# First modulation of a two-layer decoder by halves of the model dimension, with three half units ahead

## The chip, the core and the metric

One core of a Trainium2 chip runs the whole program. The metric is device time in microseconds, the median of three runs. Engines: TensorE (PE; weight loads PEld), VectorE (DVE), ScalarE (ACT), GpSimd (POOL), and SyncE (SP), which issues transfers; POOL issues transfers too.

## The reference

```python
c_act = jax.nn.silu(c)
for i in range(2):
    mod = c_act @ ada_w[i] + ada_b[i]                       # 1024 -> 6 x 1024
    sh1, sc1, g1, sh2, sc2, g2 = jnp.split(mod[:, None, :], 6, axis=-1)
    h = rms_norm(x, norm_mix[i]) * (1.0 + sc1) + sh1
    y = dilated_attention(h, ...) if i == 0 else hgrn2_mixer(h, ...)
    x = x + g1 * y
    h = rms_norm(x, norm_ffn[i]) * (1.0 + sc2) + sh2
    x = x + g2 * swiglu(h, w1, w3, w2)
```

x is 256 tokens of 1024 channels in float32. Attention has 8 heads of 128 in each of three dilation groups, and q and k are normalised per head ahead of the scores.

## The kernel before

**Units.** All dense weights stream through TensorE in 126 units of 128 x 2048 floats: SP loads a unit into a ring of six buffers (`raw`, L291 to L303), ScalarE rounds it into `whi` (`round_unit`, L835; L833 is its helper), VectorE writes the rest into `wlo` (`split_unit`, L1171), and TensorE does three products for each of two tiles of 128 tokens: hi by hi, hi by lo, lo by hi (`unit`, L441), 24 matmuls of 512 columns. `pe_unit` counts finished units and frees the buffers. Units 0 to 35 are the attention's q, k, v weights, nine for each of four pairs of heads; in units 0 to 7 of a pair two successive units hold the upper and lower half of the model dimension for one chunk of 512 columns, unit 8 has all of it for 256 columns.

**Activations.** The normalised x is transposed (`norm_t`, L473), multiplied and shifted by the modulation ("affine": `norm_affine`, L1253, on VectorE for channels 0 to 511, `norm_round`, L872, on ScalarE for the others), rounded to `hT_hi`, and the rest goes to `hT_lo` (`norm_rest`, L1263).

**Modulation.** For each block of 1024 columns of ada_w, VectorE adds eight transfers of 512 KB, each multiplied by a column of silu(c), into `acc` (`ada_op`, L1179), whose first row the bias was loaded into; TensorE then adds over partitions by multiplying with ones (`reduce_task`, L505), and VectorE takes the result (`ada_evac`, L1205; `scale_gain`, L1224). Blocks 0 and 1 are shift and scale of layer 0. They pass through eight buffers that overlie other tiles (`first_w`, L146); POOL issues their transfers (L346), and each sum is two halves of 512 columns (L1196). Later blocks use two buffers (`ada_w`, L351). `ada_done` (L1627) says how many sums are done by unit m, `tasks_at` (L1617) which reduction follows which unit.

**Order at the start.** SP loads x, seven small loads of rows (c among them), five for the table of the position bias, then unit 0, which waits for the first eight sums (L293). VectorE (L1303 to L1332) clears `acc`, takes the columns, does the 16 sums with the two normalisations between them, splits unit 0, then affine and rest. TensorE (L523 to L532) transposes the rows, forms the table, transposes x, reduces blocks 0 and 1, and `first_units` (L484) does units 0 and 1 tile by tile. From then on each engine runs a loop over units (`qkv_extra`): square, reduce, rsqrt and normalise of a finished q/k chunk (`qk_square` L904, `qk_reduce` L1334, `qk_normalise` L1341), its transposes (`qk_transposes`, L548), and attention of the pair before.

Of the kernel before, what the change touches and what calls it, by code (L numbers as in the profile page):

```python
# [13 lines left out]
P = 128  # L14
# [18 lines left out]
PREFETCH = 3  # L33
# [6 lines left out]
ADA_BLOCKS = 6 * D // ADA_COLS  # L40
ADA_FFN0 = 8 * KC
# [50 lines left out]
def hybrid_trunk(nc, a, out):  # L92
    TABLE = 2 * P + P - 1
    GH = NG * HEADS
    with ExitStack() as ctx:
# [23 lines left out]
        rows = sb("rows", [64, P])  # L119
        cols = sb("cols", [P, 64])  # L120
# [25 lines left out]
        first_w = [part(at, [ADA_COLS]) for at in (0, 1024, 2048, 5120, 6144, 7168, 8192, 11264)]  # L146
# [38 lines left out]

        def hidT(v, n):
            return v[:, 2 * (n % 4):2 * (n % 4) + 2, :]
# [5 lines left out]
        first_in = [sem(f"first_in{i}") for i in range(FIRST)]  # L193
        bias_in = [sem(f"bias_in{i}") for i in range(2)]
        names = """x_in rows_in masks_in rel_in tab_out out_done
            rounded split pe_unit
            pool_setup
            cols_t cols_s cact_s lbd_s lb_s
            ada_used ada_half ada_red ada_ev adab_in0 adab_in1 ada_zero
# [16 lines left out]
        def pieces(m):  # L216

            if m < M_OUT0:
                pr, j = divmod(m, QU)
                w = a["attn_w_qkv"][0]  # L220
# [59 lines left out]
        def _(sp):  # L280
            sp.dma_start(x[:], a["x"][0].rearrange("(t p) d -> p t d", p=P)).then_inc(s["x_in"], 16)
            for n, (name, r0, nr) in enumerate(ROWS):
                src = a[name].rearrange(ROW_AP[name], d=P)
                sp.dma_start(rows[r0:r0 + nr, :], src).then_inc(s["rows_in"], 16)
            for g in range(NG):
                sp.wait_ge(s["pool_setup"], 4)
                sp.dma_start(rel3[g * BUCKETS:(g + 1) * BUCKETS, g * HEADS:(g + 1) * HEADS],
                             a["rel_bias"][:, g * HEADS:(g + 1) * HEADS]).then_inc(s["rel_in"], 16)
            sp.dma_start(rel3[NG * BUCKETS:, :], a["mask_rows"]).then_inc(s["rel_in"], 16)
            sp.dma_start(tabw, a["distance_table"]).then_inc(s["rel_in"], 16)  # L290
            for m in range(UNITS):  # L291
                if m == 0:
                    sp.wait_ge(s["ada_used"], KC)  # L293
                if PREFETCH <= m < RAW:
                    sp.wait_ge(s["split"], m - PREFETCH + 1)
                if m >= RAW:
                    sp.wait_ge(s["pe_unit"], m - RAW + 1)
                if m == M_FFN0 + 8:
                    sp.wait_ge(s["att_nm"], 2 * HEADS)
                    sp.dma_start(levels, a["pair_masks"][:, P:]).then_inc(s["masks_in"], 16)  # L300
                for src, nk, c0, n in pieces(m):
                    slot = raw[:, m % RAW, :].rearrange("p (k n) -> p k n", k=nk)
                    sp.dma_start(slot[:, :, c0:c0 + n], src).then_inc(raw_in[m % RAW], 16)  # L303
                if m == 2:
                    sp.dma_start(diagonal[:], a["pair_masks"][:, 0:P]).then_inc(s["masks_in"], 16)
# [3 lines left out]
                    load_bias(sp, 0)  # L309
                    load_bias(sp, 1)  # L310
# [11 lines left out]
        def _(pool):  # L322
# [7 lines left out]
            pool.memset(tiny[:], 1e-37).then_inc(s["pool_setup"], 1)  # L330
            def ada_load(n):

                layer, b, k = n // (ADA_BLOCKS * KC), n // KC % ADA_BLOCKS, n % KC
                if k == 0:

                    blk = ADA_BLOCKS * layer + b
                    if blk >= 2:
                        pool.wait_ge(s["ada_red"], tasks_until(blk - 2))
                        pool.memset(acc[:, blk % 2], 0.0).then_inc(s["ada_zero"], 1)
                    pool.wait_ge(s["ada_zero"], max(1, blk))  # L340
                    pool.dma_start(acc[0:1, blk % 2, :], a["ada_b"][layer:layer + 1, b * ADA_COLS:(b + 1) * ADA_COLS]
                                   ).then_inc(s[f"adab_in{blk % 2}"], 16)
                if n < 2 * KC:
# [1331 lines left out]
```

## Time and profile before

| | before |
|---|---|
| median of three runs (lowest to highest) | 886.08 us (885.64 to 886.27) |
| profiled execution: its time, its span | 886.16 us, 884.1 us |
| PE busy | 836.9 us, 95% |
| DVE, ACT, POOL busy | 612.6, 428.0, 124.7 us |
| mean granted TensorE clock | 0.996 |
| bytes moved, mean rate | 188.97 MB, 214 GB/s |

The span runs from the first to the last instruction. A windows row gives for one stretch the busy time of PE, PEld, DVE, ACT and POOL in this order, then the granted clock as a share of 2.4 GHz, the DMA engines' share and their rate. A timeline row gives start, duration, engine, line, operation, output and inputs with their shapes, and how many were merged; in brackets stand the idle time before it and what ended that. The chain of waits is followed back from the last instruction to what released each step.

### The profile page before, as it was taken

What the parts mean: (1) busy time and instruction counts of PE and PEld (TensorE: products, weight loads), DVE (VectorE), ACT (ScalarE), POOL (GpSimd) and SP (SyncE); (2) the same over time, 40 slices, a digit from 0 to 9 for tenths busy, and PEclk for the clock granted to TensorE, in tenths of its full rate; (3) what the DMA queues carried; (4) which work ended last, traced back from release to release, by engine and by line L of the source; (5) the groups of instructions that cost most, each with busy time, mean ns of one, the idle gap of its engine ahead of it and who ended that gap; (6) DMA issues with size and microseconds to landing.
All of it is one profiled execution on the core that took longest, in us unless ns stands there. A gap on an engine that the chain in (4) does not pass through costs nothing.

```text
span 884.1 us, 10810 instructions
## 1 busy us (share of the span) xinstructions
PE 836.9 (95%) x4195; PEld 701.9 (79%) x4195; DVE 612.6 (69%) x736; ACT 428.0 (48%) x532; POOL 124.7 (14%) x160
## 2 busy tenths in 40 slices
PE   1598999999999989999999999999999999999998
PEld 0577888887888877888888877888988788888886
DVE  5968787777787866657756765787767665654554
ACT  3254464554554546444334446768476554433431
POOL 4101010111010100001010000376630000000000
PEclk9999999999999999999999999999999999999999
DMA  9899788878878743688887754443343477765521
GB/s 339 292 284 306 267 260 266 259 246 252 260 258 249 245 134 106 222 263 280 275 284 247 249 178 139 152 139 101 138 137 106 162 249 236 234 213 188 191 96 48
DMA packets 120040, 188.97 MB, mean 214 GB/s; under 512 B 5628, under 2 KB 91062, under 8 KB 119990
## 3 DMA queue, kind: packets, MB, share of 16 engines
q1 hardware_dynamic: 105782, 137.90, 48.5%
q0 software_dynamic: 14208, 50.39, 16.7%
q8 instruction: 34, 0.56, 0.3%
q14 instruction: 16, 0.13, 0.0%
HBM read 187.18 MB, written 1.09 MB: 213 GB/s over the span
## 4 chain that ended last, share of the span: by engine, by line
PE 83%; DVE 7%; DMA 3%; ACT 3%; issue 2%; SPq 2%; DVEq 0%; ACTq 0%
PE bank L449 69%; PE bank L761 3%; PE bank L598 2%; PE bank L573 2%; DMA raw<-in_attn_w_qkv_dram 1%; PE bank L554 1%; DVE acc L1201 1%; PE bank L519 1%; DVE wlo L1176 1%; PE bank L712 1%; DMA arena<-in_distance_table_dram 1%; ACT arena L882 1%; SPq L303 1%; DMA bias_rows<-arena 1%; PE bank L516 1%
## 5 line engine op out<-in xcount | busy, mean ns | idle before, releaser
L1176 DVE TENSOR_TENSOR wlo<-raw,whi 128x2048 fp32r<-128x2048 f32 x123 | 285.2, 2322 | 51.4 <-ACT whi L833 51.3
L833 ACT ACTIVATE whi<-raw 128x2048 fp32r<-128x2048 f32 x123 | 235.4, 1916 | 35.6 <-DMA raw<-in_attn_w_qkv_dram 29.2
L449 PE MATMUL bank<-whi,hT_hi 128*128 128x512 f32 (+1 forms) x776 | 211.3, 395 | 5.6 <-ACT hT_hi L833 5.6
L449 PE MATMUL bank<-wlo,hT_hi 128*128 128x512 f32 (+1 forms) x800 | 209.0, 384 | 0.7 <-DVE wlo L1176 0.7
L449 PE MATMUL bank<-whi,hT_lo 128*128 128x512 f32 (+1 forms) x776 | 200.4, 381 | 0.0
L449 PEld LDWEIGHTS bank<-wlo,hT_hi 128*128 128x128 f32 x800 | 147.6, 190 | 32.3 <-DVE wlo L1176 2.1
L449 PEld LDWEIGHTS bank<-whi,hT_hi 128*128 128x128 f32 x776 | 139.8, 191 | 35.4 <-issue 11.1
L449 PEld LDWEIGHTS bank<-whi,hT_lo 128*128 128x128 f32 x776 | 142.2, 188 | 28.5
L351 POOL DMA_DIRECT2D ada_w<-in_ada_w_dram x80 | 42.6, 532 | 523.4 <-DVE acc L1201 523.4
L1201 DVE SCALAR_TENSOR_TENSOR acc<-ada_w,cact,acc 128x1024 f32<-128x1024 f32 x80 | 102.3, 1278 | 4.4 <-DMA ada_w<-in_ada_w_dram 3.1
L1040 ACT ACTIVATE arena<-bank 128x256 f32<-128x256 f32 x44 | 14.5, 382 | 168.9 <-PE bank L449 168.9
L1452 DVE TENSOR_TENSOR arena<-bank,arena 128x256 f32<-128x256 f32 x44 | 16.6, 419 | 114.3 <-ACT arena L1040 114.3
L449 PE MATMUL bank<-whi,oT_hi 128*128 128x512 f32 x240 | 69.0, 404 | 0.0
L449 PE MATMUL bank<-whi,oT_lo 128*128 128x512 f32 x240 | 65.7, 391 | 0.0
L449 PE MATMUL bank<-wlo,oT_hi 128*128 128x512 f32 x240 | 65.6, 390 | 0.0
L449 PEld LDWEIGHTS bank<-wlo,oT_hi 128*128 128x128 f32 x240 | 45.0, 188 | 9.8
L449 PEld LDWEIGHTS bank<-whi,oT_lo 128*128 128x128 f32 x240 | 45.1, 188 | 9.8
L833 ACT ACTIVATE oT_hi<-bank 128x512 fp32r<-128x512 f32 (+1 forms) x38 | 17.6, 464 | 67.4 <-PE bank L598 47.7
L449 PEld LDWEIGHTS bank<-whi,oT_hi 128*128 128x128 f32 x240 | 43.1, 188 | 7.9 <-issue 0.5
L833 ACT ACTIVATE arena<-bank 128x512 f32<-128x512 f32 (+2 forms) x58 | 27.6, 525 | 22.3 <-PE bank L449 9.7
L946 ACT ACTIVATE arena<-arena,small 128x768 f32<-128x768 f32 (+1 forms) x16 | 12.5, 779 | 33.4 <-DVE small L1373 24.2
L367 POOL TENSOR_TENSOR arena<-arena 128x512 f32<-128x512 f32 x7 | 14.9, 2127 | 82.3 <-DVE arena L1489 73.6
(146 smaller groups left out, 767.2 us busy)
## 6 DMA issues: line engine op xcount, KB each, us to landing
raw<-in_ffn_w_dram SPq DMA_DIRECT2D x88, 512.0 KB, 4.9
ada_w<-in_ada_w_dram POOLq DMA_DIRECT2D x80, 512.0 KB, 5.1
raw<-in_attn_w_qkv_dram SPq DMA_DIRECT2D x64, 512.0 KB, 5.9
raw<-in_ffn_w_dram SPq DMA_DIRECT2D x22, 1024.0 KB, 4.9
raw<-in_hgrn_w_in_dram SPq DMA_DIRECT2D x16, 1024.0 KB, 5.4
arena<-in_ada_w_dram POOLq DMA_DIRECT2D x16, 512.0 KB, 6.4
raw<-in_attn_w_qkv_dram SPq DMA_DIRECT2D x4, 1024.0 KB, 5.5
raw<-in_attn_w_out_dram SPq DMA_DIRECT2D x4, 1024.0 KB, 7.0
```

Source lines behind the costliest of these rows:

```text
L351: pool.dma_start(ada_w[:, n % ADA_RING], a["ada_w"][layer, k * P:(k + 1) * P, b * ADA_COLS:(b + 1) * ADA_COLS]).then_inc(ada_in[n % ADA_RI ...
L367: pool.tensor_tensor(v(E)[:, :, 0, :], mid, v(Gk)[:, :, 0, :], ALU.subtract)
L449: mm = nc.tensor.matmul(dst[t][c][:, 0:n], lhs[:, k0 + k, t * P:(t + 1) * P], w[:, k, c * 512:c * 512 + n], start=start and k == 0, stop=s ...
L573: mm = nc.tensor.matmul(dst, qT[:, pr % 2, g, base + qt * P:base + (qt + 1) * P], kT[:, pr % 2, g, base:base + w], start=True, stop=True)
L598: mm = nc.tensor.matmul(out_bank(J), vN[:, pr % 2, kt, c:c + P], probs(J)[1][:, i * P:(i + 1) * P], start=i == 0, stop=i == len(todo) - 1)
L761: mm = nc.tensor.matmul(y, k_[:, tok], cols_t, start=True, stop=True)
L833: return nc.scalar.activation(dst, src, ACT.Copy)
L946: nc.scalar.activation(pr_, pr_, ACT.Exp, bias=stat(J, 2), accum_out=stat(J, 3)).then_inc(s["att_p"], 1)
L1040: i = nc.scalar.activation(sil[:, t], gate_bank(j, t)[:, 0:FC], ACT.Silu)
L1176: nc.vector.tensor_tensor(wlo[:, m % RAW, :], raw[:, m % RAW, :], fp(hi_of(m)), ALU.subtract).then_inc(s["split"], 1)
L1201: nc.vector.scalar_tensor_tensor(out=acc[:, blk % 2], in0=w, scalar=cact[:, k:k + 1], in1=acc[:, blk % 2], op0=ALU.mult, op1=ALU.add).then ...
L1452: i = nc.vector.tensor_tensor(hid[:, t], gate_bank(j, t)[:, FC:2 * FC], sil[:, t], ALU.mult)
```

## The change

Layer 0's shift and scale are formed in two halves of the model dimension: `first_w` buffers now hold 512 columns of shift beside 512 of scale. SP issues all early transfers in one queue: c, two first-half transfers, x, the other six, unit 0 in two halves, then the second half's eight between units 1, 2 and 3. The rows, a row form of the bias and the position table's inputs are issued by POOL. VectorE sums all 1024 columns in one instruction, the first of eight as a plain multiply, so that `acc` needs no clearing, and adds the bias as columns. ScalarE copies the transposed x to `hT`, and affine works in place. Once the first half of `hT` is ready, TensorE does the first halves of units' chunks 0, 1 and 2 (units 0 to 2 in a new order, `ORDER0`), and reduces the second half's sums within unit 2; units 3 to 5 complete the three chunks. The q/k steps of the first pair follow at units 3 to 7. The later blocks' sums begin at unit 6, eight per five units (before: from the first unit, eleven per eight), with reductions moved to match; layer 1's gate bound gets its sigmoid in the recurrence; the loads of the bias table's rows go behind units 8 and 9, and that of the diagonal mask behind unit 20.

```diff
+            def first_load(n):
+                blk, k = divmod(n, KC)
+                if blk:
+                    sp.wait_ge(s["first_sum"], k + 1)
+                sp.dma_start(first_w[k].rearrange("p (w c) -> p w c", w=2),
+                             halves(a["ada_w"][0, k * P:(k + 1) * P, :], blk)).then_inc(first_in[n], 16)
...
+            sp.dma_start(rows[0:KC, :], a["c"].rearrange("a (k d) -> (a k) d", d=P)).then_inc(s["c_in"], 16)
+            for n in range(2):
+                first_load(n)
+            sp.dma_start(x[:], a["x"][0].rearrange("(t p) d -> p t d", p=P)).then_inc(s["x_in"], 16)
+            for n in range(2, KC):
+                first_load(n)
+            for k in range(0, 4, 2):
+                for src, nk, c0, n in pieces(0):
+                    slot = raw[:, 0, :].rearrange("p (k n) -> p k n", k=nk)
+                    sp.dma_start(slot[:, k:k + 2, c0:c0 + n], src[:, k:k + 2, :]
+                                 ).then_inc(raw_in[0] if k else s["half_in"], 16)
+            first_load(KC)
+            load_unit(1)
+            for n in range(KC + 1, KC + 5):
+                first_load(n)
+            load_unit(2)
+            for n in range(KC + 5, 2 * KC):
+                first_load(n)
+            for m in range(3, UNITS):
...
+                load_unit(m)
+                if m == RAW - 1:
...
+                if m in (RAW + 2, RAW + 3):
...
+            for name, r0, nr in ROWS:
+                src = a[name].rearrange(ROW_AP[name], d=P)
+                pool.dma_start(rows[r0:r0 + nr, :], src).then_inc(s["rows_in"], 16)
+            src = a["ada_b"][0:1, 0:2 * D].rearrange("a (k d) -> (a k) d", d=P)
+            pool.dma_start(rows[BIAS0:BIAS0 + 2 * KC, :], src).then_inc(s["rows_in"], 16)
...
+            def first_reduce(half, dst):
+                pe.wait_ge(s["first_sum"], KC * (half + 1))
+                for j in range(KC):
+                    mm = nc.tensor.matmul(dst[:, j:j + 1], acc[:, half, j * P:(j + 1) * P], ones[:, 0:1],
+                                          start=True, stop=True)
+                mm.then_inc(s["mod_red"], 1)
...
+            def first_half(m):
...
+                if m == 0:
+                    pe.wait_ge(s["half_rounded"], 1)
+                    pe.wait_ge(s["xn_hi"], 1)
+                    product(hT_hi, w[0], 0, True, False, ks=(0, 1))
+                    pe.wait_ge(s["rounded"], 1)
+                    product(hT_hi, w[0], 0, False, False, ks=(2, 3))
+                else:
+                    pe.wait_ge(s["rounded"], m + 1)
+                    product(hT_hi, w[0], 0, True, False)
+                pe.wait_ge(s["xn_lo"], 1)
+                product(hT_lo, w[0], 0, False, False)
+                pe.wait_ge(s["xn_hi"], 2)
+                product(hT_hi, w[0], 1, True, False)
+                pe.wait_ge(s["xn_lo"], 2)
+                product(hT_lo, w[0], 1, False, False)
+                if m == 2:
+                    first_reduce(1, bank[7])
+                pe.wait_ge(s["split"], m + 1)
+                product(hT_hi, w[1], 0, False, False)
+                product(hT_hi, w[1], 1, False, False).then_inc(s["pe_unit"], 1)
+            first_half(0)
             pe.wait_ge(s["tab_cp"], 1)
+            pe.wait_ge(s["mod_sum"], 1)
+            first_half(1)
+            pe.wait_ge(s["h0_raw"], 4)
+            first_half(2)
...
+                if m < 6:
+                    b = chunk_bank(m % 3)
+                    for t in range(T):
+                        unit(m, hT_hi, hT_lo, 4, 4, 512, [[bank[b]], [bank[b + 1]]], False, True, tiles=(t,),
+                             high=[("xn_hi", 3 + t)], low=[("xn_lo", 3 + t)])
...
+            def first_round(half, t):
+                cut = slice(t * P, (t + 1) * P)
+                if half:
+                    act.wait_ge(s["mod_ev"], 2)
+                    for kc in range(6, 8):
+                        i = nc.scalar.activation(hT[:, kc, cut], hT[:, kc, cut], ACT.Identity, bias=first_shift(kc),
+                                                 scale=mod_a[:, 0, 0, kc:kc + 1])
+                    i.then_inc(s["h0_aff_s"], 1)
+                    act.wait_ge(s["h0_aff_s"], t + 1)
+                act.wait_ge(s["h0_aff"], 2 * half + t + 1)
+                copy(hT_hi[:, 4 * half:4 * half + 4, cut], hT[:, 4 * half:4 * half + 4, cut]).then_inc(s["xn_hi"], 1)
...
+            act.wait_ge(s["tab_mm"], 1)
+            copy(tabT, bank[2][0:GH, 0:TABLE]).then_inc(s["tab_cp"], 1)
+            act.wait_ge(s["half_in"], 32)
+            copy(whi[:, 0, 0:UNIT // 2], raw[:, 0, 0:UNIT // 2]).then_inc(s["half_rounded"], 1)
+            act.wait_ge(raw_in[0], 32)
+            copy(whi[:, 0, UNIT // 2:], raw[:, 0, UNIT // 2:]).then_inc(s["rounded"], 1)
+            first_round(0, 0)
+            first_round(0, 1)
             round_unit(1)
-            norm_round(0, 1)
+            round_unit(2)
+            round_unit(3)
+            first_round(1, 0)
+            first_round(1, 1)
...
+            def first_sum(blk, k):
+                dve.wait_ge(first_in[KC * blk + k], 16)
+                n = KC * blk + k
+                if k == 0:
+                    nc.vector.tensor_scalar(acc[:, blk], first_w[k], cact[:, k:k + 1], None, ALU.mult
+                                            ).then_inc(s["first_sum"], 1)
+                    return
+                dve.wait_ge(s["first_sum"], n)
+                nc.vector.scalar_tensor_tensor(out=acc[:, blk], in0=first_w[k], scalar=cact[:, k:k + 1], in1=acc[:, blk],
+                                               op0=ALU.mult, op1=ALU.add).then_inc(s["first_sum"], 1)
...
+            def first_affine(half, t):
+                cut = slice(t * P, (t + 1) * P)
+                for kc in range(4 * half, 4 * half + (2 if half else 4)):
+                    i = nc.vector.tensor_scalar(hT[:, kc, cut], hT[:, kc, cut], mod_a[:, 0, 0, kc:kc + 1],
+                                                first_shift(kc), ALU.mult, ALU.add)
+                i.then_inc(s["h0_aff"], 1)
...
+            first_sum(0, 0)
+            first_sum(0, 1)
+            norm_scale(0, 0)
+            first_sum(0, 2)
+            norm_scale(0, 1)
+            first_sum(0, 3)
...
+            for k in range(4, KC):
+                first_sum(0, k)
+            first_modulation(0)
+            dve.wait_ge(s["h0_raw"], 4)
+            first_affine(0, 0)
+            first_affine(0, 1)
+            first_rest(0, 0)
+            first_rest(0, 1)
             split_unit(0)
+            first_sum(1, 0)
             split_unit(1)
+            for k in range(1, KC):
+                first_sum(1, k)
+            split_unit(2)
+            first_modulation(1)
+            first_affine(1, 0)
+            first_affine(1, 1)
+            first_rest(1, 0)
+            first_rest(1, 1)
+            split_unit(3)
...
-    return 2 * KC + (m + 1 if m < 4 else 4 + (m - 3) * 11 // 8)
+    return 2 * KC + max(0, m - 5) * 8 // 5
```

## Rows read from the trace of the kernel before

**Rows 1.** Windows view: stretch, length, busy us of five engines (instructions), clock, DMA, GB/s

```profile
0.00:41.08 41.08, 12.92 (x52) 10.48 (x52) 30.53 (x57) 10.13 (x16) 13.03 (x32) 1.00 0.94 336
2.00:22.00 20.00, 3.19 (x10) 1.69 (x11) 11.51 (x25) 6.18 (x13) 7.96 (x15) 1.00 0.98 372
52.00:60.00 8.00, 8.00 (x37) 6.64 (x36) 2.03 (x2) 2.88 (x3) 0.53 (x1) 1.00 1.05 353
69.00:71.50 2.50, 2.49 (x8) 2.20 (x9) 2.50 (x2) 1.34 (x2) 0.00 (x0) 0.50 1.11 360
```

**Rows 2.** Timeline of TensorE: start, us, engine, line, operation, count, idle before, releaser

```profile
25.91 3.57 PE L519 MATMUL bank<-ones,acc 128*128 128x1 f32 x16 [0.67 <-DVE acc L1196]
...
41.08 2.05 PE L449 MATMUL bank<-whi,hT_hi 128*128 128x512 f32 x4 [1.58 <-ACT hT_hi L833]
...
69.01 1.11 PE L554 MATMUL bank<-ident,arena 128*128 128x128 f32 x4 [2.76 <-DVE arena L1351]
```

**Rows 3.** The chain of waits, in order of time: start, us, what

```profile
70.13 6.56 PE bank L449 x24
...
95.75 5.75 PE bank L449 x48
...
101.93 0.86 PE bank L516 x2
102.79 5.49 PE bank L449 x24
```

**Rows 4.** The tile view of x, us from issue to landing

```profile
DMA to landing us min/median/max: 5.0/5.0/5.0
```

**Rows 5.** The timeline of ScalarE (ACT)

```profile
10.54 1.06 ACT L867 ACTIVATE sq<-x 128x1024 f32<-128x1024 f32 x1
...
12.04 0.20 ACT L855 ACTIVATE small<-small 128x1 f32<-128x1 f32 x1
...
34.17 1.91 ACT L833 ACTIVATE whi<-raw 128x2048 fp32r<-128x2048 f32 x1 [20.33 <-DMA raw<-in_attn_w_qkv_dram]
...
40.30 0.63 ACT L833 ACTIVATE hT_hi<-arena 128x512 fp32r<-128x512 f32 x1 [4.22 <-DVE arena L1258]
...
40.84 1.49 ACT L882 ACTIVATE arena<-bank,mod_b,mod_a 128x128 f32<-128x128 f32 x4
...
58.94 1.06 ACT L910 ACTIVATE sq<-bank 128x512 f32<-128x512 f32 x2
```

**Rows 6.** The timeline of VectorE (DVE), start to 111 us

```profile
21.82 0.14 DVE L1237 TENSOR_SCALAR small<-small 128x1 f32<-128x1 f32 x1
...
23.14 9.35 DVE L1196 SCALAR_TENSOR_TENSOR acc<-arena,cact,acc 128x512 f32<-128x512 f32 x14
...
38.84 1.37 DVE L1258 TENSOR_SCALAR arena<-bank,mod_a,mod_b 128x128 f32<-128x128 f32 x4
...
43.02 0.69 DVE L1268 TENSOR_TENSOR hT_lo<-arena,hT_hi 128x512 fp32r<-128x512 f32 x1 [1.36 <-ACT hT_hi L833]
...
67.00 0.17 DVE L1237 TENSOR_SCALAR small<-small 128x8 f32<-128x8 f32 x1
...
68.87 2.28 DVE L1176 TENSOR_TENSOR wlo<-raw,whi 128x2048 fp32r<-128x2048 f32 x1
71.07 1.28 DVE L1201 SCALAR_TENSOR_TENSOR acc<-ada_w,cact,acc 128x1024 f32<-128x1024 f32 x1
72.27 1.21 DVE L1338 TENSOR_REDUCE small<-sq 128x8 f32<-128x1024 f32 x1
...
110.83 2.67 DVE L1201 SCALAR_TENSOR_TENSOR acc<-ada_w,cact,acc 128x1024 f32<-128x1024 f32 x2
```

**Rows 7.** The timeline of VectorE in the recurrence

```profile
561.11 1.38 DVE L1474 TENSOR_SCALAR arena<-arena,lb 128x256 f32<-128x256 f32 x4
```

**Rows 8.** The timeline of POOL, transfers of the first eight sums

```profile
3.93 4.19 POOL L346 DMA_DIRECT2D arena<-in_ada_w_dram  x8
```

**Rows 9.** TensorE's waits between 70 and 340 us: us in total, times, longest

```profile
PE bank L554 <- DVE arena L1351: 2.1, 2, 1.5
```

More of the change, by code:

```diff
@@ L219, in pieces @@
                 pr, j = divmod(m, QU)
+                j = ORDER0[j] if pr == 0 else j
                 w = a["attn_w_qkv"][0]
@@ L280, in _ @@
         def _(sp):
[L281 to L288, printed above, removed]
@@ L388, in chunk_end, with chunk_bank, qk_bank, qk_sets @@
         def chunk_end(n):
+            if n < 3:
+                return 4 + n
             pr, c = divmod(n, 5)
             return pr * QU + (2 * c + 2 if c < 4 else 9)
+        def chunk_bank(n):
+            return 4 if n == 2 else 2 * (n % 2)
+        def qk_bank(n, which):
+            return bank[7] if n < 3 and which else bank[6]
+        def qk_sets(m):
+            pr, j = divmod(m, QU)
+            if pr == 0:
+                return [(j - 5, which) for which in range(2)] if 5 <= j <= 7 else []
+            return [(3 * pr + (j - 3) // 2, (j - 3) % 2)] if pr < PAIRS and 3 <= j <= 8 else []
+        def qk_last(m):
+            pr, j = divmod(m, QU)
+            first = 3 if pr == 0 else 1
+            step = 1 if pr == 0 else 2
+            n, odd = divmod(j - first, step)
+            return 3 * pr + n if pr < PAIRS and odd == 0 and 0 <= n < 3 else None
         def blocks_of(qt):
@@ new lines, in _ @@
+            pe.wait_ge(s["c_in"], 16)
+            pe.wait_ge(s["pool_setup"], 5)
+            nc.tensor.transpose(bank[0][:, 0:KC], rows[0:KC, :], ident[0:KC, 0:KC]).then_inc(s["c_t"], 1)
+            pe.wait_ge(s["rows_in"], 16 * (len(ROWS) + 1))
+            nc.tensor.transpose(bank[1][:, 0:NROWS], rows[0:NROWS, :], ident[0:NROWS, 0:NROWS]).then_inc(s["cols_t"], 1)
+            norm_t(0, 0)
+            norm_t(0, 1)
+            pe.wait_ge(s["rel_in"], 16 * 5)
+            nc.tensor.matmul(bank[2][0:GH, 0:TABLE], rel3, tabw, start=True, stop=True).then_inc(s["tab_mm"], 1)
@@ new lines, in _, with product @@
+            first_reduce(0, bank[3])
+            def first_half(m):
+                b = chunk_bank(m)
+                w = [v.rearrange("p (k n) -> p k n", k=4) for v in (hi_of(m), wlo[:, m % RAW, :])]
+                def product(lhs, w, t, start, stop, ks=range(4)):
+                    for k in ks:
+                        mm = nc.tensor.matmul(bank[b + t][:], lhs[:, k, t * P:(t + 1) * P], w[:, k, :],
+                                              start=start and k == 0, stop=stop and k == 3)
+                    return mm
+                if m == 0:
[4 more added lines that the diff above has]
+                    product(hT_hi, w[0], 0, False, False, ks=(2, 3))
+                else:
+                    pe.wait_ge(s["rounded"], m + 1)
[11 more added lines that the diff above has]
+                product(hT_hi, w[1], 1, False, False).then_inc(s["pe_unit"], 1)
@@ L612, in qkv_extra @@
                         att_transposes(J)
-                if pr < PAIRS and 3 <= j <= 8:
-                    qk_transposes(3 * pr + (j - 3) // 2, (j - 3) % 2)
-            first_units(0, 0, [[bank[0]], [bank[1]]])
-            for m in range(PURE):
-                if m >= 2:
-                    qkv_unit(m)
+                for n, which in qk_sets(m):
+                    qk_transposes(n, which)
+            for m in range(3, PURE):
+                qkv_unit(m)
                 qkv_extra(m)
```

272 lines of the change are left out of this document (125 added, 147 removed).

## Prediction, made before the changed kernel ran

> **What bounds the kernel now.** I read the busy time by stretch first [rows 1]. TensorE is busy for 12.92 of the first 41.08 us; over the whole span it is busy for 836.9 of 884.1 us (the table ahead). So 28 of its 47 idle us lie ahead of the first weight product, which starts at 41.08 [rows 2]. From there the chain of waits is TensorE's own matmuls, one unit of 24 in 5.49 us [rows 3], and an earlier start is worth its whole length unless something gives it back. So I walk the new start along each engine until unit 9, where both kernels do the same work again. Before, unit 9 starts at 102.79 [rows 3].
>
> What fills the 41 us is a chain on VectorE: 16 sums of the modulation, then 2.2 us for a weight split, then the affine steps; TensorE waits for all of it. The transfers run at 372 GB/s meanwhile [rows 1]. After the start one more wait matters: 2.76 us ahead of the transposes at 69.01 [rows 2], and with it the clock: granted 0.50 (the 1.2 GHz level) from 69.0 to 71.5 [rows 1], so that the 24 matmuls there took 6.56 instead of 5.49 [rows 3].
>
> **The first half, step by step.** Model columns 0 to 511 of shift and scale now need only 8 transfers of 512 KB. In the queue c, two of these and x go first. x alone landed 5.0 us after its issue [rows 4], about 5.7; 1.05 MB ahead of it at 372 GB/s adds 2.8, c and its share of queueing about 0.5: 9.0 (bounds 8.5, and 10.7 if the 1.05 MB take 5.0 too). The sums have begun by then. ScalarE's statistics of a tile run from 10.54 to 12.24 [rows 5], 1.7: 10.7. From here VectorE is never idle:
> - two normalisations of 1.32 (21.82 to 23.14 [rows 6]) and sums 2 and 3 of 1.28 between them: 15.95; the columns and two small operations, some 0.5: 16.45;
> - sums 4 to 7. Two dependent sums took 2.67, one 1.28 [rows 6], so each further one costs 1.39: 3 x 1.39 + 1.28 = 5.45, to 21.9. The last of the eight transfers, 5.3 MB into the queue, has landed by 17 at 372 GB/s, and would by 20.5 at 290;
> - the reduction on TensorE, at the 3.57 of 25.91 [rows 2] (TensorE is idle before it, as it nearly was there; warm it would be half of that): 25.5; bias and gain, two tiny dependent operations, 0.4: 25.9;
> - affine on 4 blocks of 128 columns, tile 0. No row has this form. From PSUM four took 1.37 [rows 6]; from SBUF four of twice the width took 1.38 [rows 7]. Half of the latter's data leaves 0.7 to 1.37; I take 1.1, since a fixed part remains: 27.0, tile 1 at 28.1. ScalarE rounds in 0.63 [rows 5], so TensorE's first product starts at 27.8 instead of 41.08;
> - two rests of 0.69 [rows 6] and the wait for the second rounding: 29.6; split of unit 0, 2.2 (68.87 to 71.07 [rows 6]): 31.8.
>
> **The second half.** VectorE goes on: sum 8 as a plain multiply, which no row shows (at most a sum's 1.28, at least half of it; I take 0.8, since it reads one tensor as the operation of [rows 7] does), split of unit 1: 34.8. Seven sums: 6 x 1.39 + 1.28 = 9.62, to 44.4. Split of unit 2: 46.6. Bias and gain: 47.0. ScalarE then takes half of the affine (two of the four that took 1.49 [rows 5], 0.75) and a rounding (0.63) for each tile: 48.4 and 49.8. Rest of tile 1: 50.5. Split of unit 3, last in the order: 52.7.
>
> TensorE in this time: three half units of 5.49 from 27.8, about 1.6 us of slow clock at their start, and the second reduction after 44.4. It ends near 48.3. The slow clock and the reduction cost nothing here, since VectorE's chain ends later. Unit 3 does its first sixth at 48.4 and then waits for its split until 52.7, 3.4 us; that is longer than the 2.76 that the clock did not survive [rows 1, 2], so I add the 1.6 seen there (1.07 on the unit, 0.55 on the transposes). Unit 3 ends at 52.75 + 4.57 + 1.6 = 58.9.
>
> What a row cannot show is whether this very gap drops the clock. The Trainium skill (TensorE: Matmul & The Clock Gate, Part 1: The HAM clock gate) has the throttled state as the default that activity releases and idleness brings back; the row at 69.0 agrees with it. If the clock stayed up here the sum would be 1.6 lower.
>
> **Units 4 to 8.** Unit 4 ends at 64.4. The next wait is on chunk 1: square 1.06, round of unit 7 1.91 [rows 5], split 2.2, normalise 1.87 (67.00 to 68.87 [rows 6]), 7.04 in a row, so 71.5, while TensorE has unit 5 and two groups of transposes (0.5 each) and is there at 70.9. The 1.21 us reduction [rows 6] lies beside the rounding. Then unit 6 (77.0), transposes (78.0), unit 7, transposes (84.5), unit 8 at its 5.75 [rows 3]: unit 9 starts at 90.2. Before: 102.79. Two row reductions of 0.86 [rows 3] that ran ahead of it now run behind it: 102.79 - 90.2 - 1.7 = 10.9 us gained.
>
> **What else moves.** Twelve small loads go from SP to POOL's queue, at 0.53 of issue each (8 in 4.19 [rows 8]), 6.3 us; begun at 3.9 as POOL's first ones were, they would be issued by 10.2 and landed 5 later; the table's matmul sits ahead of the first reduction in TensorE's order, which is 21.9, so some 5 us of cover. Without it, each us late is a us of the first half. The bias-table loads move behind units 8 and 9, the diagonal behind unit 20, on SP: needed by unit 9's scores and the recurrence, landed long before. The SP queue holds all of it: 16 transfers, x and units 0 to 3, 13.7 MB, must be down for the rounding of unit 3, which has to end by 47.0: landed by 45.1. At the 353 GB/s of 52 to 60, where POOL issued one load and SP the rest [rows 1], it is 41, the queue beginning at 2. If that cover goes, see the rivals. Dropping VectorE's clearing of acc, which lay ahead of the chain, and moving the sigmoid of the gate bound to the recurrence, where TensorE has work queued, I count as nothing (at most 0.4 there).
>
> Sums 16 on begin at unit 6 and come 8 per 5 units instead of 11 per 8. Where two fell on a unit whose normalisation TensorE needs next, it waited: 2.1 us in two places [rows 9]. By the new schedule two fall there in units 20, 22 and 29, and with more slack in 15 and 24, no longer in 11: about 0.6 more in all (bounds 0 and 4). Sum: 884.1 - 10.9 + 0.6 = 873.8 of span, and with the 2.06 us around it 875.9 against the profiled execution's 886.16, which lies 0.08 over the median of 886.08. Forecast **875.8**.
>
> **Rivals.** (1) One queue supplies less than I think. If unit 3's weights land after 45.1, ScalarE holds its rounding, and the second half's affine behind it. It decides below 13.7 MB / 43 us = 318 GB/s. At 280, the weights land at 50.9, round to 52.8, ScalarE's two tiles 55.6, rest and split 58.5: 5.8 later, **881.6**. For it: strided 2 KB pieces that no row shows. Against: both stretches of [rows 1].
>
> (2) The same mechanism far enough is slower than before: transfers in one queue not overlapping at all. x's 1.05 MB in 5.0 us is 210 GB/s [rows 4]; 13.7 MB then end at 67, the split at 74.8, and 875.8 + 22 = **898**. It turns to a loss where the weights land 10.3 us later than rival 1's limit, after 55.4, which is below 256 GB/s. Against it: 353 GB/s from 52 to 60 in loads of the same 512 KB [rows 1]. The Trainium skill (DMA: Bandwidth & Descriptors) advises 1 MiB or more per transfer (Bandwidth), and its fit for one transfer of POOL's kind, 2.0 us plus the bytes at 436 GB/s (Anatomy of one DMA), gives an estimate of 3.2 us for 512 KB and some 85 us for these loads one by one, a still larger loss. The trace disagrees with that use of it as long as several are in flight, at 353.
>
> (3) The denser later sums cost a wait at each of those five units, at the longest seen, 1.5 [rows 9]: 5 x 1.5 - 2.1 = 5.4, less the 0.6 already in the sum, **880.6**. For it: two such waits happened. Against: the others of before had slack.
>
> (4) The small loads on POOL's queue come 3 us later than their cover: **878.8**. And the change may not do what it says: if the first half's reduction waits for anything of the second, the start falls back to about 41 and with the rest unchanged to **886**; but the first half's waits name only the first eight sums.
>
> **How the numbers follow.** Forecast 0.68 (own range 871.5 to 878.5: x early 0.5, clock kept 1.6, warm reduction 1.7, affine 0.4 on one side; x late 1.7 and later sums on the other), rival 1 0.12, rival 3 0.09, rival 4 0.05 (0.03 of it unchanged), rival 2 0.06 (0.02 of it near 886). The range 871.5 to 882.5 holds the forecast and the slower-gaining cases and leaves the rest out. A change of 0.2% is about what this kernel's measurement can tell. Faster 0.91, same 0.05, slower 0.04.
>
> **What would show it.** First weight product near 27.8; a gap of about 3.4 us in unit 3, ended by the split, with clock 0.5 behind it; unit 9 at about 90; VectorE busy without a hole from 11 to 52. If the first product is at 28 and unit 9 much later than 90, look for ScalarE waiting on raw (rival 1) or POOL's loads. I am wrong altogether if TensorE idles for weights after unit 3, or if waits for VectorE through units 10 to 35 exceed 5 us.

## The result, and the profile after

| | before | after |
|---|---|---|
| median (lowest to highest), same job | 885.86 us (883.37 to 886.27) | 880.88 us (879.99 to 882.01) |
| ratio of medians, 95% interval | | 0.9946 [0.9929, 0.9964] |
| profiled execution: time, span | 886.16, 884.1 us | 881.23, 879.4 us |

The gain is 5.0 us; forecast were 10.3. The time lies inside the stated range, but the gain is about half of what the sum gave. Line numbers of after: `unit` 509, `first_half` 607, `first_reduce` 585, transposes of q/k 670, values of attention 715, rounding (helper) 948, split 1313, later sums 1324, first sums 1333 and 1337, `refine` of the normalisations 1393 to 1398, normalise 1511, clearing 378.

Windows of after, columns as in [rows 1]: the stretch ahead of the first product, the stretch 2 to 22 again, ten microseconds of the second half's transfers, and unit 3 behind its wait:

```profile
0.00:28.54 28.54, 9.58 (x36) 7.17 (x37) 14.72 (x31) 11.53 (x19) 8.77 (x24) 1.00 0.97 338
2.00:22.00 20.00, 6.00 (x20) 3.65 (x20) 11.91 (x21) 9.13 (x18) 6.06 (x12) 1.00 1.03 360
40.00:50.00 10.00, 9.93 (x52) 8.17 (x50) 8.78 (x12) 4.37 (x7) 1.10 (x2) 1.00 1.10 355
53.45:57.00 3.55, 3.55 (x9) 2.83 (x10) 3.55 (x2) 0.62 (x1) 0.00 (x0) 0.53 1.10 349
```

TensorE's timeline of after, which answers [rows 2]: reduction, first product (before 41.08), unit 3 with its wait, and the wait ahead of chunk 1 (before 2.76 us at 69.01):

```profile
22.50 3.57 PE L585 MATMUL bank<-ones,acc 128*128 128x1 f32 x16 [3.61 <-DVE acc L1337]
28.54 2.05 PE L607 MATMUL bank<-whi,hT_hi 128*128 128x512 f32 x4 [2.47 <-ACT hT_hi L948]
...
49.18 1.17 PE L509 MATMUL bank<-whi,hT_hi 128*128 128x512 f32 x4
53.45 2.07 PE L509 MATMUL bank<-wlo,hT_hi 128*128 128x512 f32 x4 [3.10 <-DVE wlo L1313]
55.32 1.76 PE L509 MATMUL bank<-whi,hT_lo 128*128 128x512 f32 x4
...
72.47 1.21 PE L509 MATMUL bank<-whi,hT_hi 128*128 128x512 f32 x4 [0.86 <-DVE arena L1511]
```

VectorE's timeline of after, the operations that no row of before had shown (affine, the plain multiply) and the chain around them:

```profile
26.51 2.25 DVE L1356 TENSOR_SCALAR arena<-arena,mod_a,small 128x128 f32<-128x128 f32 x8
...
30.07 2.28 DVE L1313 TENSOR_TENSOR wlo<-raw,whi 128x2048 fp32r<-128x2048 f32 x1
32.27 0.75 DVE L1333 TENSOR_SCALAR acc<-arena,cact 128x1024 f32<-128x1024 f32 x1
32.93 2.29 DVE L1313 TENSOR_TENSOR wlo<-raw,whi 128x2048 fp32r<-128x2048 f32 x1
35.13 9.61 DVE L1337 SCALAR_TENSOR_TENSOR acc<-arena,cact,acc 128x1024 f32<-128x1024 f32 x7
44.66 2.29 DVE L1313 TENSOR_TENSOR wlo<-raw,whi 128x2048 fp32r<-128x2048 f32 x1
```

The chain of waits of after (start, us, what), 48 matmuls of unit 8 and 24 of unit 9 in one piece; less the 5.75 of unit 8 [rows 3], unit 9 starts at 91.21 (before 102.79):

```profile
85.46 11.22 PE bank L509 x72
```

TensorE's waits of after between 70 and 340 us, which answer [rows 9]:

```profile
PE bank L670 <- DVE arena L1511: 4.3, 5, 1.7
PE bank L715 <- ACT arena L948: 3.4, 1, 3.4
```

So the start went as worked out and then 6.9 of the 11.6 us gained by unit 9 were given back, where 2.3 were counted (two row reductions of 0.86, and 0.6).

**Where they went.** Marks from TensorE's timelines of the profiled executions; "attention" is from unit 8's first product to the end of the 3.3 us wait for ScalarE at the attention's end, "tail" from there to the column reduction near 350. b0_again and a0_again are the two kernels once more, side by side; the others come below. Two profiles are left out of the table: c2_order_one_ahead (tail 25.0) and e1_sums_after_norm (26.2).

| execution | first product | unit 8 | attention | tail | span |
|---|---|---|---|---|---|
| before | 41.08 | 95.19 | 234.9 | 23.7 | 884.1 |
| b0_again | 41.11 | 92.71 | 234.9 | 25.1 | 883.0 |
| after | 28.54 | 85.22 | 238.6 | 26.3 | 879.4 |
| a0_again | 28.23 | 85.51 | 237.9 | 25.3 | 878.0 |
| e2_clear_later | 29.23 | 86.83 | 237.6 | 23.7 | 877.8 |
| e3_unit3_order | 28.27 | 81.36 | 239.5 | 25.3 | 875.9 |
| e4_all_sums_first | 41.68 | 98.48 | 238.1 | 25.2 | 891.5 |
| e5_one_ahead | 28.88 | 86.01 | 238.6 | 25.1 | 879.4 |
| d3_small_sums | 28.01 | 84.88 | 232.6 | 26.0 | 872.9 |
| c3_order_clear | 27.81 | 80.09 | 236.0 | 26.2 | 871.7 |
| c4_order_clear_three | 28.87 | 81.85 | 234.4 | 25.0 | 870.7 |
| b1_pace_alone | 42.20 | 92.09 | 239.9 | 25.2 | 887.4 |

Three theories for what was given back. A: the later sums ahead of normalisations, priced at 0.6, cost more (rival 3's mechanism). B: their transfers. C: the clock.

### The profile page after: what moved, and what is told of

The parts are those of the page before. It is cut to its first block, busy times and chain, and to the rows that moved or that the text cites. A ratio compares the mean times of both kernels' runs of the same rounds, so it can differ in the third digit from the quotient of the medians.

```text
span 879.4 us, 10801 instructions
## 1 busy us (share of the span) xinstructions
PE 837.4 (95%) x4196; PEld 702.3 (80%) x4196; DVE 611.0 (69%) x723; ACT 427.9 (49%) x533; POOL 121.6 (14%) x154
## 4 chain that ended last, share of the span: by engine, by line
PE 75%; DVE 12%; ACT 6%; issue 4%; DMA 2%; POOL 1%; SPq 0%; DVEq 0%; ACTq 0%; POOLq 0%
PE bank L509 61%; DVE acc L1324 2%; DVE wlo L1313 2%; PE bank L876 2%; PE bank L607 2%; PE bank L715 2%; DMA ada_w<-in_ada_w_dram 2%; ACT whi L948 1%; PE bank L689 1%; PE bank L577 1%; PE bank L827 1%; PE bank L670 1%; DVE acc L1337 1%; DMA x<-in_x_dram 1%; ACT arena L993 1%
## 5 line engine op out<-in xcount | busy, mean ns | idle before, releaser
L1313 DVE TENSOR_TENSOR wlo<-raw,whi 128x2048 fp32r<-128x2048 f32 x123 | 285.2, 2324 | 44.9 <-ACT whi L948 44.7
L948 ACT ACTIVATE whi<-raw 128x2048 fp32r<-128x2048 f32 (+1 forms) x124 | 235.5, 1902 | 15.5 <-DMA raw<-in_attn_w_qkv_dram 9.1
L509 PE MATMUL bank<-whi,hT_hi 128*128 128x512 f32 (+1 forms) x752 | 201.8, 391 | 5.0 <-ACT hT_hi L948 4.1
L509 PE MATMUL bank<-wlo,hT_hi 128*128 128x512 f32 (+1 forms) x776 | 201.6, 383 | 3.1 <-DVE wlo L1313 3.1
L509 PE MATMUL bank<-whi,hT_lo 128*128 128x512 f32 (+1 forms) x752 | 194.6, 382 | 0.0
L509 PEld LDWEIGHTS bank<-wlo,hT_hi 128*128 128x128 f32 x776 | 142.2, 189 | 32.7 <-DVE wlo L1313 4.3
L509 PEld LDWEIGHTS bank<-whi,hT_hi 128*128 128x128 f32 x752 | 134.1, 189 | 34.0 <-issue 9.9
L509 PEld LDWEIGHTS bank<-whi,hT_lo 128*128 128x128 f32 x752 | 138.0, 189 | 27.5
L948 ACT ACTIVATE arena<-bank 128x512 f32<-128x512 f32 (+3 forms) x63 | 30.3, 528 | 27.2 <-PE bank L509 11.4
L876 PEld LDWEIGHTS bank<-arena 128*128 128x128 f32 x224 | 26.1, 192 | 0.8 <-DVE arena L1667 0.3
```

What stands on the lines that cost most here:

```text
L509: mm = nc.tensor.matmul(dst[t][c][:, 0:n], lhs[:, k0 + k, t * P:(t + 1) * P], w[:, k, c * 512:c * 512 + n], start=start and k == 0, stop=s ...
L876: mm = nc.tensor.matmul(y, k_[:, tok], cols_t, start=True, stop=True)
L948: return nc.scalar.activation(dst, src, ACT.Copy)
L1313: nc.vector.tensor_tensor(wlo[:, m % RAW, :], raw[:, m % RAW, :], fp(hi_of(m)), ALU.subtract).then_inc(s["split"], 1)
```

## Experiments

**The two kernels again (a0_again, b0_again).**

> The changed kernel, unaltered, on the same chip as its variants. Theory A (waits ahead of the normalisations): again five waits of about 4.3 us for L1511 in units 12 to 30. Theory C (the clock falls more often in the changed kernel, at no fixed place): half-rate matmuls in other places than behind the wait at 320.45, for example behind the reductions of 128x1 near 201 and 547 us, each place worth 1.3 to 1.7 us, and a mean granted clock of 0.986 to 0.994. By both: about 0.9946 of the kernel before.

> The kernel before, unaltered. Theory C expects full-rate matmuls behind the 3.35 us wait at 330.13 and behind the two waits for L1351, and one short half-rate stretch near 556, as in the profile before; if half-rate stretches appear at the same places as in the changed kernel, the clock takes no part in what was given back.

a0_again 880.91 us, ratio 0.9957 [0.9941, 0.9973]; b0_again 884.88, 1.000 [0.9986, 1.0013]. TensorE's waits of a0_again between 70 and 340 us:

```profile
PE bank L670 <- DVE arena L1511: 4.0, 4, 1.7
```

The waits repeat: 0.53, 0.52, 1.28 and 1.67 in a0_again (and 0.21 for the attention's own normalisation), 0.63 and 1.47 in b0_again. The fifth of after, 0.28, does not. Attention is 3.0 us longer than in b0_again: a row reduction more and a group of transposes less make about 0.4, the waits 4.2 for 2.1, and the remaining 0.5 I take to be starting again behind them. The clock does not repeat. Window of b0_again behind the wait ahead of chunk 1 (2.09 us there), columns as in [rows 1]:

```profile
68.10:71.50 3.40, 3.40 (x17) 2.92 (x18) 3.40 (x3) 2.49 (x2) 0.00 (x0) 1.00 1.11 369
```

Where the profile of before had 0.50 [rows 1], this one has 1.00, and unit 8 comes 2.5 us earlier: 0.9 of it is there already when the wait ends (68.10 for 69.01), 1.6 come with the clock. At the attention's end it is the reverse. TensorE's timeline behind that wait, before and then after:

```profile
330.13 1.60 PE L598 MATMUL bank<-arena 128*128 128x128 f32 x12 [3.35 <-ACT arena L833]
```

```profile
323.81 2.93 PE L715 MATMUL bank<-arena 128*128 128x128 f32 x12 [3.36 <-ACT arena L948]
```

The same 12 matmuls behind the same wait run at full rate in one and near half rate in the other. Of all 14 profiles only before and e2 kept the clock there (tail 23.7); the rest lost it, b0_again too (granted clock 0.54 to 0.77 in the 6.5 us behind the wait, tail 25.0 to 26.3). So theory C as stated, more falls in the changed kernel, is not borne out there; what is shown is that one profiled execution is a poor base for what the clock costs. The mean granted clock is lower in the changed kernel's runs (0.985 to 0.994 in the eight of a0_again, 0.994 to 0.998 in the twelve of b0_again), but that does not speak for theory C either: a0_again shows 0.66 between 20 and 40 us where after shows 1.00, while the first four matmuls take the same 2.04 and 2.05 us in both and unit 8 comes within 0.3 us.

**Halving undone (e4_all_sums_first).**

```diff
+            for k in range(KC):
+                first_sum(1, k)
             first_modulation(0)
...
             split_unit(0)
-            first_sum(1, 0)
             split_unit(1)
-            for k in range(1, KC):
-                first_sum(1, k)
             split_unit(2)
```

> The changed kernel with the halving undone on VectorE: all sixteen sums come ahead of the first modulation, and the transfers, the queue, the affine steps and the half units stay. If the halving makes the gain: the first product waits for sixteen sums and for the last of their transfers, which stand behind units 0 to 2 in the queue (about 12.5 MB at 346 GB/s, 38 us), starts at about 45.5, and unit 3 no longer waits for its split; unit 9 comes about 9 us later than 91.05 and the time is about 890, above the kernel before. If instead the one queue and the sums on one engine make the gain: 881 to 884.

893.62 us, ratio 1.0078 [1.0058, 1.0098]: slower than before. TensorE's wait for the first product:

```profile
PE bank L607 <- ACT hT_hi L948: 16.1, 1, 16.1
```

The first product came at 41.68, where the kernel before has it. Unit 3 still waits 3.1 us for its split, which I had thought gone, so unit 8 is 13.0 us later than in a0_again instead of 9. So the halving makes the gain. How much it makes is less clear, since the queue keeps the order made for halves, with the second half's transfers between units 0 to 3, and the sums now wait for them. VectorE's waits of e4 between 20 and 50 us:

```profile
DVE acc L1337 <- DMA arena<-in_ada_w_dram: 6.6, 2, 3.6
DVE acc L1333 <- DMA arena<-in_ada_w_dram: 0.6, 1, 0.6
```

Without these 7.2 us whole sums would come out near 886 by my estimate (893.6 less 7.2), about the kernel before; no run has whole sums in a queue ordered for them.

**Unit 3's order (e3_unit3_order).** The unit does hi by hi and lo by hi for both tiles first and the products with `wlo` last:

```diff
+                if m == 3:
...
+                    for t in range(T):
+                        pe.wait_ge(s["xn_hi"], 3 + t)
+                        product(hT_hi, w[0], t)
+                        pe.wait_ge(s["xn_lo"], 3 + t)
+                        product(hT_lo, w[0], t)
+                    pe.wait_ge(s["split"], m + 1)
+                    product(hT_hi, w[1], 0, True)
+                    product(hT_hi, w[1], 1, True).then_inc(s["pe_unit"], 1)
+                    return
```

> The changed kernel with one edit: unit 3 does its products with the rounded weights for both tiles first and those with the weights' remainder last, so that four sixths of it lie ahead of its split instead of one sixth. If the gap of 3.1 us in unit 3 and the low clock behind it are still paid in full at the end: the gap falls to about 0.6, the clock holds, and the time falls by 2.5 (gap alone) to 4.1 (with the clock), to 876.8 to 878.4. If VectorE's chain of splits and normalisations takes over behind unit 3: the wait ahead of chunk 1 (0.86 now) grows by as much and the time stays within 1 us of 880.9.

877.66 us, ratio 0.989 [0.9869, 0.9912]. TensorE's timeline, and the window behind the wait:

```profile
49.56 1.17 PE L646 MATMUL bank<-whi,hT_hi 128*128 128x512 f32 x4 [0.16 <-ACT hT_hi L968]
...
53.84 2.14 PE L646 MATMUL bank<-wlo,hT_hi 128*128 128x512 f32 x8 [0.36 <-DVE wlo L1333]
55.81 1.08 PE L509 MATMUL bank<-whi,hT_hi 128*128 128x512 f32 x4
```

```profile
53.84:57.40 3.56, 3.56 (x15) 2.92 (x16) 3.56 (x2) 2.01 (x4) 0.00 (x0) 1.00 1.10 347
```

The wait is 0.36 instead of 3.10, the clock stays at 1.00 where after has 0.53, and unit 8 comes 4.15 us earlier than in a0_again: the gap and the slow clock behind it, 3.4 and 1.6 in the prediction, were real and were paid in full up to there. The median is 3.2 us lower than a0_again's; in this profile the clock falls again near 197 us.

**The clearing (e2_clear_later).** VectorE's timeline of after ahead of the longest wait, and GpSimd's at the same time:

```profile
247.85 2.67 DVE L1324 SCALAR_TENSOR_TENSOR acc<-ada_w,cact,acc 128x1024 f32<-128x1024 f32 x2
...
250.97 1.37 DVE L1393 TENSOR_SCALAR small<-small 128x8 f32<-128x8 f32 x1
251.04 1.30 DVE L1394 TENSOR_TENSOR small<-small 128x8 f32<-128x8 f32 x1
252.38 0.17 DVE L1396 TENSOR_TENSOR small<-small 128x8 f32<-128x8 f32 x1
```

```profile
251.34 0.97 POOL L378 MEMSET acc<- 128x1024 f32 x1
```

Two sums, then two operations of 128 x 8 that take 0.17 elsewhere and end here when the clearing ends. (The first is recorded as beginning 0.37 us ahead of the clearing; times on GpSimd are rough, so the experiment has to decide.) The edit holds the clearing back until that normalisation is done:

```diff
+                    behind = {6: 9, 7: 10}.get(blk)
+                    if behind:
+                        pool.wait_ge(s["qk_norm"], behind)
                     pool.memset(acc[:, blk % 2], 0.0).then_inc(s["ada_zero"], 1)
```

> The changed kernel with one edit: GpSimd's clearing of the accumulator (0.97 us) for the two blocks whose clearing ran at 214.25 and 251.34 waits until VectorE has finished the normalisation of that unit. Theory A1 (in the two longest waits, 1.28 and 1.67 us, the clearing itself stretches two tiny VectorE operations from 0.17 to 1.3 us): these operations return to 0.17, the two waits fall to about 0.1 and 0.5, and the time to about 878.3. Theory A2 (the two sums alone make the waits, and the stretched operations are chance): the waits stay over 1 us and the time stays near 880.9.

878.17 us, ratio 0.9894 [0.9871, 0.9916]. The same place, VectorE and then GpSimd:

```profile
249.40 2.67 DVE L1327 SCALAR_TENSOR_TENSOR acc<-ada_w,cact,acc 128x1024 f32<-128x1024 f32 x2
...
252.52 0.16 DVE L1396 TENSOR_SCALAR small<-small 128x8 f32<-128x8 f32 x1
252.59 0.16 DVE L1397 TENSOR_TENSOR small<-small 128x8 f32<-128x8 f32 x1
...
254.39 2.28 DVE L1316 TENSOR_TENSOR wlo<-raw,whi 128x2048 fp32r<-128x2048 f32 x1
```

```profile
254.59 0.95 POOL L381 MEMSET acc<- 128x1024 f32 x1 [1.69 <-DVE arena L1514]
```

TensorE's waits for the normalisation between 70 and 340 us:

```profile
PE bank L673 <- DVE arena L1514: 1.6, 3, 0.5
```

They fall from 4.3 in after and 4.0 in a0_again to 1.6 us (1.28 gone, 1.67 to 0.53), and the time by 2.7. Theory A1 holds: the clearing, not the sums alone, makes 2.4 us of these waits. In this profile attention is only 0.3 us shorter than in a0_again, because the clock fell once behind the reduction at 201 us (four matmuls of 512 columns in 1.82 and 1.91 instead of 1.07); c3 below, without such a fall, has 1.9 less. The Trainium skill (SBUF — State Buffer, Who interferes with whom) has a pair of ports that GpSimd shares with some VectorE operations, `tensor_scalar` among them, and that one instruction holds whole; with two inputs from SBUF only a reading GpSimd operation is in the way. The rows agree with both: 1.37 for the `TENSOR_SCALAR` beside the clearing, 2.28 as ever for the split beside it.

**The sums' time (d3_small_sums).**

```diff
+                c = slice(0, 64 if n < ada_done(QU * PAIRS - 1) else ADA_COLS)
-                nc.vector.scalar_tensor_tensor(out=acc[:, blk % 2], in0=ada_w[:, n % ADA_RING], scalar=cact[:, k:k + 1],
...
+                nc.vector.scalar_tensor_tensor(out=acc[:, blk % 2, c], in0=ada_w[:, n % ADA_RING, c],
```

> The changed kernel with the later sums of the attention units cut from 1024 columns to 64 (this leaves out most of the later modulation); their transfers, the clearing and the reductions stay. It prices VectorE's time in these sums. Theory A: the waits ahead of the normalisations (4.2 us) and the restarts behind them (1 us) go, the stretch from unit 8 to the wait at the attention's end falls from 238 to 233 us, the time to about 876. If transfers, clearing or the clock make the loss, the stretch stays above 236.

874.9 us, ratio 0.9871 [0.985, 0.9892]. From unit 8 on no wait for the normalisation (L1512 in this kernel) is left, attention is 5.3 us shorter than in a0_again, the time 6.0 less, while the transfers remain and VectorE waits for them longer than in after (9.6 us, after 6.6). So not the transfers but VectorE's work ahead of the normalisation is what TensorE waits for in after: theory A. The run does not part the sums from the clearing: with short sums no clearing meets these small operations any more (none of 128 x 8 takes over 0.4 us). e2 does that.

**Two ways to move the sums (e1_sums_after_norm, e5_one_ahead).** Behind the normalisation, and one unit on:

```diff
+                late = qk_last(m - 1) is not None
+                if not late:
+                    for n in range(ada_done(m - 1), ada_done(m)):
+                        ada_op(n)
...
+                if late:
+                    qk_normalise(qk_last(m - 1))
+                    for n in range(ada_done(m - 1), ada_done(m)):
+                        ada_op(n)
```

> The changed kernel with one edit: in every attention unit whose normalisation VectorE still has to do, the later modulation sums come behind that normalisation instead of ahead of it. Theory A (what was given back behind unit 9 is lost where one or two sums of 1.28 to 2.67 us stand ahead of a normalisation for which TensorE's transposes wait): the waits for L1511 in units 12 to 30, 4.3 us in 5, all but vanish and with them about 1 us of restarts after each wait; 880.9 - 5 = about 876. Theory B (the loss lies in the sums' transfers or in the clock behind the wait at the attention's end): the waits move to another place and the time stays within 1.5 us of 880.9.

```diff
-    return 2 * KC + max(0, m - 5) * 8 // 5
+    return 2 * KC + max(0, m - 5) * 8 // 5 - (m in (15, 20, 22, 24, 25)) + (m == 28)
```

> The changed kernel with one edit: the pace of the later sums is shifted by one unit where two fell in a unit that normalises (units 15, 20, 22, 24, 29), so that one stands there and the other in a neighbouring unit; order and transfers stay. Theory A: the waits of 0.54, 0.52 and 1.28 us behind units 20, 22 and 24 go, that of 1.67 behind unit 29 falls to about 0.3 or stays near 1.2 if the clearing still meets it; about 3 to 4 us less than the unaltered changed kernel in the same job. Theory B (the moved sums then wait for their transfers, as those behind the normalisation did): waits of VectorE for ada_w above 12 us and no gain.

e1: 904.71 us, ratio 1.0203 [1.0175, 1.0231], a plain miss: 24 us slower than the changed kernel where I expected 5 faster. e5: 881.04, 0.9953 [0.9937, 0.9968], no gain. VectorE's waits for the sums' transfers in the attention, of after (91 to 325 us) and of e1 (85 to 355 us):

```profile
DVE acc L1324 <- DMA ada_w<-in_ada_w_dram: 6.6, 6, 2.2
```

```profile
DVE acc L1324 <- DMA ada_w<-in_ada_w_dram: 41.0, 19, 4.8
```

VectorE's timeline of e5 at one of the new waits, and TensorE's behind it:

```profile
231.44 1.28 DVE L1324 SCALAR_TENSOR_TENSOR acc<-ada_w,cact,acc 128x1024 f32<-128x1024 f32 x1
235.83 1.28 DVE L1324 SCALAR_TENSOR_TENSOR acc<-ada_w,cact,acc 128x1024 f32<-128x1024 f32 x1 [3.10 <-DMA ada_w<-in_ada_w_dram]
...
237.22 0.62 DVE L1549 TENSOR_SCALAR arena<-arena,small 128x768 f32<-128x768 f32 x1
```

```profile
237.90 0.88 PE L698 MATMUL bank<-ident,arena 128*128 128x128 f32 x6 [2.41 <-DVE arena L1549]
```

The transfers use two buffers, and each is issued only when the sum two before it is done, 5.0 us at the median from issue to landing. Sums moved late, or two in each of four units in a row (25 to 28 in e5), find no data; VectorE waits in order, and the attention's own normalisation behind the sum (237.22 here) is late: TensorE waits 2.4 us for it. e5 did remove three of the four waits it aimed at, and left 0.29 of the fourth. Theory B is what limits the remedy, not what made the loss.

**The pace alone (b1_pace_alone).** The kernel before with

```diff
-    return {7: [3], 8: [4], 14: [5], 19: [6], 25: [7], 27: [8], 32: [9]}.get(m, []) + late.get(m - M_FFN0, [])
+    return {12: [3], 14: [4], 19: [5], 23: [6], 27: [7], 28: [8], 32: [9]}.get(m, []) + late.get(m - M_FFN0, [])
...
-    return 2 * KC + (m + 1 if m < 4 else 4 + (m - 3) * 11 // 8)
+    return 2 * KC + max(0, m - 5) * 8 // 5
```

> The kernel before with one part of the change alone: the later sums begin at unit 6, eight per five units, with the reductions in the units that the change gives them. If the new pace by itself makes what was given back in the attention units: four to five waits ahead of normalisations instead of two, about 4.2 us instead of 2.1, two of them with the clearing in them, and the kernel 2 us slower than before, about 887.5 where the kernel before has 885.4. If the pace costs only beside the new start: the waits stay near 2.1 us and the time within 0.7 of the kernel before.

887.22 us, ratio 1.0006 [0.9993, 1.002]: no measurable difference, so neither sentence holds as written: the waits are those of the first, the time is nearer the second. TensorE's waits for the normalisation over the span:

```profile
PE bank L554 <- DVE arena L1351: 4.4, 5, 1.7
```

Four of them, 0.56, 0.50, 1.25 and 1.70, are those of after; the fifth, 0.36 at 67.99, is what is left of the 2.76 (2.09 in b0_again) ahead of chunk 1, since no sums stand there any more. The pace makes the later waits by itself, and pays for them at the start. In the changed kernel, I take it, that pay cannot show, since there unit 3's split sets the start; this is argued, as no run has the new start with the old pace.

**Together (c2_order_one_ahead, c3_order_clear, c4_order_clear_three).** e3 and e2 with e5's pace, with the pace as it is, and with

```diff
+    return 2 * KC + max(0, m - 5) * 8 // 5 - (m in (15, 20, 22))
```

> Unit 3's order, the later clearing and the shifted pace together. If the three causes are apart: 4.1 for unit 3 and 3 to 4 for the waits below the unaltered changed kernel, about 873.5, which is near the forecast of 875.8 less the 4.1 that it did not count on. If the clock takes it back: full-rate waits gone, but half-rate stretches at other places, and 876 to 878.

> The changed kernel with unit 3's order and the later clearing, and the pace of the sums left as the change has it. If the two causes are apart: 4.1 from unit 3 and 2.4 from the clearing below the 880.9 of the changed kernel, about 874.4, and below the kernel with the shifted pace too (875.4), since no run of units with two sums each makes VectorE wait for transfers (its waits for ada_w stay near 6 us instead of 13). If the waits only move: 877.

> The kernel with unit 3's order and the later clearing, and besides the pace shifted by one unit in units 15, 20 and 22 alone, so that no four units in a row have two sums each. If the two waits of 0.53 behind units 20 and 22 are all that is in it: 1 to 1.4 below the kernel without the shift, about 873. If the moved sums wait for their transfers: waits of VectorE for ada_w above 10 us and 874 to 876.

875.39 us, 0.9894 [0.9874, 0.9914]; 873.46, 0.9862 [0.9844, 0.9879]; 871.2, 0.9836 [0.9816, 0.9856]. c2 missed its 873.5: it has a new wait of 2.99 us at 232, like e5. c3 met its sum (874.4). c4's sums do wait for transfers (13.0 us on VectorE), yet where it costs nothing; TensorE's waits for the normalisation between 65 and 335 us are then

```profile
PE bank L693 <- DVE arena L1534: 1.0, 2, 0.5
```

c4 beats both kernels, by 14 and some 10 us.

## Why the prediction was right, and where it was wrong

**The start: right.** Forecast and after: first eight sums end 21.9 and 22.4; affine 1.1 a tile, 1.13; first product 27.8 and 28.54; plain multiply 0.8 and 0.75; seven sums 9.62 and 9.61, ending 44.4 and 44.7; gap 3.4 and 3.10; clock 1.6 lost, and 1.65 (the two groups from 53.45 to 56.92 took 3.47, at full rate 1.82); unit 9 at 90.2 and 91.21. e4 shows that halving makes it, though not how much, e3 that gap and clock count.

**Rivals 1, 2 and 4: did not happen.** The queue moved 355 GB/s (limit 318), and ScalarE began to round unit 3 at 41.29 (it had to end by 47.0); the first half waited for VectorE's sums, not for POOL's loads.

**"What else moves": the step that failed.** The mechanism and its units were named (20, 22, 29, and 24 "with more slack", which waited 1.28), the term was mis-sized: 0.6, where the waits themselves grew by 2.1 from b0_again to a0_again, and where from unit 9 to the end of the wait at 330.13 and 323.81 the profiled pair shows 232.6 for 227.3, or 3.5 without the two reductions, restarts among it. Both lie inside the bounds 0 and 4. Rival 3 had this mechanism at 880.6, though at five waits of 1.5; it was 0.5, 0.5, 1.3 and 1.7. That its time is so near the 880.88 measured is luck: the waits explain less than it put on them, and the clock made up the rest. I took the 2.1 of [rows 9] as two sums too many each time. But the longer, 1.46, held a clearing too. VectorE, GpSimd and TensorE in the profile of before:

```profile
208.44 1.19 DVE L1237 TENSOR_SCALAR small<-small 128x8 f32<-128x8 f32 x1
```

```profile
208.64 0.97 POOL L339 MEMSET acc<- 128x1024 f32 x1
```

```profile
211.42 0.66 PE L554 MATMUL bank<-ident,arena 128*128 128x128 f32 x4 [1.46 <-DVE arena L1351]
```

The operation takes 1.19 us where it takes 0.17 at 67.00 [rows 6], so 1.0 of the 1.46 is the clearing. The new pace puts two clearings ahead of normalisations, and e2 gets both back.

**The clock at the base: the other step.** The sum stands on one execution of before. In it the clock fell at 69 [rows 1] and I counted that loss as won; in b0_again it did not fall, the wait was 0.7 shorter, and unit 8 came 2.5 us earlier. In the same execution the clock held behind the wait at the attention's end, and I let it hold; in 12 of 14 profiles it fell, after's among them, 2.5 us between the two tails. Either pair thus lacks about 2.5 us that the rows of one execution promised. "Wrong altogether if waits for VectorE through units 10 to 35 exceed 5 us" did not come true: 4.6.

For the profiled pair the missing 5.6 us are 1.0 up to unit 9, 2.9 in the attention (3.5 less 0.6), 2.5 in the tail, less 0.9 that the rest of the span came out shorter. Of that some 0.3 goes with the clock: between 540 and 560 us it is 0.91 in before and b0_again and 1.00 in after and a0_again, and the changed kernel's profiles that have 0.91 there (e2, e3, e5) take 529.7 to 529.8 us behind the column reduction instead of 529.3 to 529.5. The rest is not explained; b1, with the pace alone, keeps the 530.2 of before. What decides whether the clock survives a given wait stays open: the program is the same, the answer is not.

## What to carry to other kernels

When work on an in-order engine is packed closer, list for each unit what stands ahead of the operation that another engine waits for, and take apart the longest such wait that the trace already shows: here 1.0 of 1.46 us was a clearing on another engine. A loss that a slow clock made in one profile is not a loss until a second profile has it. And if a unit waits for one operand of its products, do all the products that don't need it first: 4.15 us at unit 8 and 3.2 in the median here.

## What the runs showed of the hardware

- GpSimd's clearing of 128 x 1024 (0.97 us) holds up a `TENSOR_SCALAR` of 128 x 8 on VectorE, from 0.17 to 1.37 us, at two places each in after, a0_again and b1 (1.19 at one place each in before and b0_again); a split of 128 x 2048 with two SBUF inputs runs beside it in its 2.28 (e2).
- Behind a wait of 3.3 to 3.4 us TensorE's clock fell in 12 profiles and held in 2. Behind 0.36 us in unit 3 it held in all four that have that order. It can fall behind short waits too: 0.5 us and sixteen matmuls of one column, near 200 us, in e2, e3 and b1, not in after and a0_again.
